# A two-layer attention encoder on eight cores: splitting keys, queries and rotated products out of their PSUM bank, and applying layer 1's norm behind its transposes

## The chip, the cores and the metric

The kernel runs on all eight NeuronCores of one Trainium2 chip. The cores do not talk to each other; each computes 128 rows of the output. The time is that of the slowest core, in device microseconds, and a comparison takes the median over runs.

## What is computed

Two layers over 1024 frames of 1024 features, all in float32.

```python
def layer_ab(x, ...):                      # layer 0
    h = rms_norm(x, norm_g); proj = h @ w_in      # q,k,v of A and B, forget logits, gate
    ya = chunked_relbias_attention(...)           # 8 heads, own chunk of 64 and 8 before, learned bias
    yb = forgetting_attention(...)                # 8 heads, causal, bias from cumsum(log_sigmoid(forget))
    return x + (concat(ya, yb) * silu(gate)) @ w_out
def layer_c(x, ...):                       # layer 1
    h = rms_norm(x, norm_g); q, k, v, gate = split(h @ w_in)
    q, k = rope(q), rope(k)                       # 16 query heads, 2 key/value heads
    y = sliding_window_sink_gqa(q, k, v, sinks)   # softmax with one sink logit per head
    return x + (y * silu(gate)) @ w_out
out = rms_norm(layer_c(layer_ab(x)), norm_f)
rms_norm(x, g) = x * rsqrt(mean(x*x) + 1e-6) * g
```

## The kernel before

Every matrix product is done three times in a split form: an operand is kept as a rounded part (`HI`) and the rest (`LO = value - HI`), and `TERMS` multiplies HI by HI, HI by LO and LO by HI. So each value that a later product reads is written twice: ScalarE (ACT) copies it to the HI tile, and VectorE (DVE) subtracts HI from the value into the LO tile. The weights are split the same way: each 512 KB half block is rounded by ACT (L626), and its LO half is subtracted by GpSimd (POOL) or, for the first block and some of the last, by DVE (L631). All three operands of that subtraction lie in SBUF.

The work is one hand-written list of items (`schedule`, L158 to L255) which every engine walks through in the same order; each engine picks the part of an item that is its own, and semaphores order the engines. Layer 0 has four windows (`KINDS = "BABA"`) of four heads by two row tiles, eight attention steps each. In a window there are "groups": a group is one projection output in one of three PSUM banks `J` (TensorE (PE) L687), either V (one row tile), Q, K or G (the gate). While the V groups of window w run, the steps (`mic`) of window w-1 are laid between them: scores, softmax, transposes, value products, and a fold.

**K and Q groups.** `dve_group` multiplies the bank by the row roots `R` into an SBUF tile `KT` (L760, L773), which frees the bank for PE (a group may start when the group three before it has been let go: L682). ACT copies halves of `KT` to `KX` or `QD` (L720, L725), DVE subtracts (L764, L778), for Q copies both parts to the other 64 partitions (L784). First scores of a window wait for the last K (L989).

**G groups.** ACT takes the tanh (L730), DVE adds one and multiplies by the bank (L789) and multiplies by half the root (L792).

**The seam between the layers.** Rows of x are added to the output projection in `X1` (L798, L801). For each of two row tiles the item `square` sums squares on ACT (L894), `rms` finds the root (a Sqrt on ACT, L902, and five small DVE operations, L913 to L921) and writes the normed row to `HN1` with the weights `GB1` (L934), and `norm1` transposes it (PE L941) through the two banks `T`, which ACT and DVE empty as HI and LO (L946, L950). A transpose into a bank waits until its previous use has its LO part. Tile 1 goes first, tile 0 later, between the first projections of layer 1 (`KV`, `Q1`, `G1`).

**Layer 1.** `dve_rope` multiplies a group by cosines into `QR` (L1148) and by sines into an SBUF tile `QS` (L1151), adds them (L1159), PE transposes the sum (item `rot`), ACT and DVE split it (L1183, L1190), and the keys are copied to the other half (L1197). Eight pairs of heads (`mic1`) follow: scores (L1208), row maxima (L1254), exponentials (L1238), the sum of the softmax with the sink (L1262), transposes, LO of the probabilities (L950), a reciprocal (L1266), values (L1228), and the gated result (L1280), among the last projections.

**The forget chain.** In window 0, DVE subtracts the two parts of the log (L1534), PE transposes it in the middle of the K groups (L1335), and the scan on DVE, a store and two broadcasting loads give the bias of the first scores.

## Time and profile before

| | us |
|---|---|
| median of three runs | 461.42 (460.85 to 465.1) |
| the profiled execution | 463.29 |
| its span on the slowest core (core 2) | 461.5 |
| spans of the eight cores | 445.6 to 461.5 |

The profile is of the slowest core. Its page gives the busy time of each engine, with PE at 400.4 us and DVE at 304.9 us; the waits view names who waited for whom; the view by form gives the mean of one shape of an instruction; the timeline gives single ones. A busy PE also covers matmuls that run at the lower of its two clocks, 1.2 against 2.4 GHz; the column PEclk gives the granted clock as a share of the full one.

### The profile page before, as it was taken

How to read it: one execution, taken by the hardware profiler on the slowest of the kernel's cores; microseconds unless marked ns; L12 is line 12 of the kernel's file. 1: busy time of each engine (PE TensorE's matmuls, PEld its weight loads, DVE VectorE, ACT ScalarE, POOL GpSimd, SP SyncE). 2: the span in 40 equal slices, each digit the busy share in tenths (PEclk: the TensorE clock that was granted, in tenths of full speed). 3: DMA queues.
4: the chain of work that ended last, by engine and by line, in shares of the span. 5: the costliest groups of instructions: out<-in, count | busy, mean ns of one | idle time of the engine just before them, and what ended most of it. 6: DMA issues, size and time to landing. Idle time of an engine off the chain costs nothing.

```text
span 461.5 us, 7197 instructions; the slowest of 8 cores (445.6 to 461.5 us)
## 1 busy us (share of the span) xinstructions
PE 400.4 (87%) x2654; PEld 371.3 (80%) x2654; DVE 304.9 (66%) x677; ACT 226.0 (49%) x423; POOL 176.9 (38%) x136
## 2 busy tenths in 40 slices
PE   6788996989989999969999998976879897687673
PEld 4678984889989999968899998975768787687562
DVE  3696668466766556662346775676665988879965
...
GB/s 213 320 332 158 183 1 0 171 152 47 1 109 109 91 111 19 1 182 92 0 126 102 48 2 125 109 108 133 286 129 29 320 236 147 253 20 92 2 0 45
DMA packets 16258, 53.14 MB, mean 115 GB/s; under 512 B 1872, under 2 KB 3920, under 8 KB 16224
## 3 DMA queue, kind: packets, MB, share of 16 engines
...
q10 hardware_dynamic: 144, 0.02, 0.0%
...
## 4 chain that ended last, share of the span: by engine, by line
PE 65%; DVE 15%; DMA 8%; issue 6%; ACT 3%; SPq 1%; POOL 1%; DVEq 0%; ACTq 0%; POOLq 0%
PE J L687 46%; PE T L941 6%; PE S L989 5%; PE PV L1010 4%; DMA X<-in_x_rows 4%; DMA xt<-in_xt 2%; DVE rinv L1262 2%; DVE hT L875 2%; DMA BIAS_B<-cum_forget 1%; PE PV L1022 1%; DVE L L1254 1%; SPq L621 1%; DVE Y L1280 1%; DMA cum_forget<-fl 1%; DVE QD L784 1%
## 5 line engine op out<-in xcount | busy, mean ns | idle before, releaser
L631 POOL TENSOR_TENSOR W<-WRAW,W 128x1024 fp32r<-128x1024 f32 x45 | 111.7, 2502 | 127.4 <-ACT W L626 127.1
L687 PE MATMUL J<-W,hT 128*128 128x256 f32 x912 | 127.8, 297 | 1.5 <-DVE X L801 1.1
L687 PEld LDWEIGHTS J<-W,hT 128*128 128x128 f32 x912 | 119.5, 202 | 2.1 <-DVE X L801 1.3
L687 PE MATMUL J<-hT,W 128*128 128x512 f32 (+2 forms) x576 | 103.8, 340 | 0.0
L687 PEld LDWEIGHTS J<-hT,W 128*128 128x128 f32 x576 | 92.7, 195 | 7.9
L946 ACT ACTIVATE PT<-T 128x512 fp32r<-128x512 f32 (+1 forms) x72 | 33.6, 512 | 67.4 <-PE T L941 67.4
L626 ACT ACTIVATE W<-WRAW 128x1024 fp32r<-128x1024 f32 x48 | 49.1, 1052 | 0.3
L764 DVE TENSOR_TENSOR KX<-KT,KX 64x512 fp32r<-64x512 f32 (+1 forms) x32 | 31.8, 994 | 20.5 <-ACT KX L720 20.3
L950 DVE TENSOR_TENSOR PT<-T,PT 128x512 fp32r<-128x512 f32 (+1 forms) x72 | 39.1, 581 | 8.1 <-ACT PT L946 7.8
L720 ACT ACTIVATE KX<-KT 64x512 fp32r<-64x512 f32 (+1 forms) x32 | 18.0, 562 | 51.9 <-DVE KT L760 51.7
L687 PE MATMUL J<-WR,yT 128*128 128x512 f32 x144 | 39.2, 419 | 0.3 <-DVE yT L950 0.3
L687 PE MATMUL J<-WVF,hT 128*128 128x264 f32 x192 | 28.1, 309 | 9.9 <-DVE hT L875 6.6
L687 PEld LDWEIGHTS J<-WVF,hT 128*128 128x128 f32 x192 | 26.6, 210 | 11.6 <-DVE hT L875 7.7
L941 PE MATMUL T<-identR,L 128*128 128x128 f32 x232 | 34.0, 284 | 2.1 <-DVE yT L950 2.1
L1027 ACT ACTIVATE L<-L,negm 128x640 f32<-128x640 f32 (+2 forms) x32 | 30.9, 964 | 10.2 <-DVE negm L1055 10.1
L989 PE MATMUL S<-KX,QD 128*128 128x384 f32 (+2 forms) x128 | 30.6, 359 | 5.3 <-DVE nmpart L1055 2.8
L631 POOL TENSOR_TENSOR WR<-WRRAW,WR 128x1024 fp32r<-128x1024 f32 x11 | 26.7, 2424 | 20.0 <-ACT WR L626 19.9
L687 PEld LDWEIGHTS J<-WR,yT 128*128 128x128 f32 x144 | 27.6, 201 | 6.1 <-DVE yT L950 0.7
L941 PEld LDWEIGHTS T<-identR,L 128*128 128x128 f32 x232 | 27.1, 146 | 3.0 <-issue 2.3
L1117 POOL COPY BIAS_A<-farc 128x256 f32<-128x256 f32 x16 | 6.5, 406 | 59.3 <-DVE negm L1055 58.8
L989 PEld LDWEIGHTS S<-KX,QD 128*128 128x128 f32 x128 | 21.8, 192 | 8.2 <-DVE nmpart L1055 3.2
L1124 POOL TENSOR_TENSOR BIAS_A<-SMALL,HK 128x384 f32<-128x384 f32 x12 | 10.5, 878 | 28.1 <-DMA HK<-in_ext_bias 28.1
...
## 6 DMA issues: line engine op xcount, KB each, us to landing
...
```

The source lines that it names most:

```text
L626: nc.scalar.activation(parts[HI], raw, ACT.Copy).then_inc(s_wh[h], 1)
L631: eng.tensor_tensor(parts[LO], raw, parts[HI].bitcast(F32), ALU.subtract)\
L687: mm = nc.tensor.matmul(J[gr.g % 3][:, 0:width(gr)], lhsT, rhs, start=(m == 0), stop=(m == per - 1))
L720: ins = nc.scalar.activation(KX[own(h), gr.i // 2 * 2 + h, token_range(gr)], KT[own(h), 0:width(gr)], ACT.Copy)
L764: ins = nc.vector.tensor_tensor(KX[other(h), head, tok], KT[own(h), 0:width(gr)], KX[own(h), head, tok].bitcast(F32), ALU.subtract)
L941: mm = nc.tensor.transpose(T[use % 2][:, P * n:P * n + P], source, ident)
L946: nc.scalar.activation(out_hi, columns, ACT.Copy).then_inc(s_hi, 1)
L950: nc.vector.tensor_tensor(out_lo, columns, hi.bitcast(F32), ALU.subtract).then_inc(s_lo, 1)
L989: mm = nc.tensor.matmul(o, QD[:, hl, h, P * i:P * i + P], KX[:, h, P * (k0 + j0):P * (k0 + j0 + nj)], start=(hl == HI), stop=(hl == LO and ...
L1010: mm = nc.tensor.matmul(PV[:, 0:2 * P], values, PT[c % 2][:, :, P * t:P * t + P], start=(j0 + t == 0), stop=(j0 + t == nk - 1))
L1027: nc.scalar.activation(L[:, s % 2, 0:P * nk], L[:, s % 2, 0:P * nk], ACT.Exp, bias=negm[:, s % 4, 0:1], scale=-1.0, accum_out=rs[:, s % 4, ...
L1124: ins = nc.gpsimd.tensor_tensor(bias[:, 2 * P:EXT].rearrange("p (t k) -> p t k", t=3), pads, table[:, ::-1].rearrange("p (t k) -> p t k", ...
```

## The change

- **K and Q groups**: the product with the roots is written back to its own PSUM bank. ACT and DVE split from there, and the bank is let go only after the last subtraction. For Q, ACT writes HI to both halves of the partitions (four copies instead of two) and DVE writes LO to both (four subtractions instead of two and two copies). `KT` is gone.
- **G groups**: ACT adds one and multiplies by half the root in a second activation; DVE keeps one multiplication.
- **Rope**: the sine products go to the unused half of the PSUM bank, two instructions for all heads instead of one for each head; the root of the row is multiplied in. The other half of the keys is split from PSUM too, by two more ACT copies and two more DVE subtractions for each tile.
- **Layer 1's norm**: `HN1` and `GB1` (and its 512 KB load) are gone. `norm1` transposes `X1` itself. The norm weights, now columns of `SMALL`, are applied per 128 columns as ACT and DVE empty the `T` banks: eight of each per tile instead of two of each. The root comes in later: in rope, in V (`rsh1`), in the gates, and as `root1` in the sum of the softmax, which becomes two one-column operations instead of one two-column operation. `rms` moves behind `norm1`, for tile 1 behind step 8, for tile 0 behind `queries(1)`.
- **The root's chain** has four DVE operations instead of five for one column (six instead of five for two).

```diff
-    items += a[:1] + [("rms", 1), ("mic", w, 8)] + a[1:] + [("norm1", 1), ("mic", w, 9)]
+    items += a[:1] + [("norm1", 1), ("mic", w, 8), ("rms", 1)] + a[1:] + [("mic", w, 9)]
     items += group("KV", 0, 1, True, False) + [("y", 0, late)] + queries(0) + [("rot", 0)]
-    items += out_late(0) + [("square", 0), ("rms", 0)]
-    items += gates(0) + [("rot", 1)] + queries(1) + [("norm1", 0)] + gates(1) + [("rot", 2)]
+    items += out_late(0) + [("square", 0)]
+    items += gates(0) + [("norm1", 0), ("rot", 1)] + queries(1) + [("rms", 0)] + gates(1) + [("rot", 2)]
     items += group("KV", 0, 0, False, True)
...
-                                               KT[own(h), 0:width(gr)], ACT.Copy)
+                                               j[own(h), 0:width(gr)], ACT.Copy)
...
-                    ins = nc.scalar.activation(QD[own(h), HI, 2 * gr.i + h, :], KT[own(h), 0:QT], ACT.Copy)
+                    for rows in (own(h), other(h)):
+                        ins = nc.scalar.activation(QD[rows, HI, 2 * gr.i + h, :], j[own(h), 0:QT], ACT.Copy)
...
-                ins = nc.scalar.activation(SG[:, gr.i, :], j[:, 0:CB], ACT.Tanh, scale=rsh[:, gr.i:gr.i + 1])
+                half = rsh[:, gr.i:gr.i + 1]
+                nc.scalar.activation(SG[:, gr.i, :], j[:, 0:CB], ACT.Tanh, scale=half).then_inc(s_tanh, 1)
+                act.wait_ge(s_tanh, OWN * gr.n + gr.i + 1)
+                ins = nc.scalar.activation(SG[:, gr.i, :], SG[:, gr.i, :], ACT.Identity, bias=half, scale=half)
...
-                nc.vector.tensor_tensor(KT[:, 0:width(gr)], j[:, 0:width(gr)], R[:, tok], ALU.mult).then_inc(s_j, 1)
+                nc.vector.tensor_tensor(j[:, 0:width(gr)], j[:, 0:width(gr)], R[:, tok], ALU.mult).then_inc(s_kq, 1)
                 dve.wait_ge(s_jhi, gr.e + 1)
                 for h in range(2):
                     head = gr.i // 2 * 2 + h
-                    ins = nc.vector.tensor_tensor(KX[other(h), head, tok], KT[own(h), 0:width(gr)],
+                    ins = nc.vector.tensor_tensor(KX[other(h), head, tok], j[own(h), 0:width(gr)],
                                                   KX[own(h), head, tok].bitcast(F32), ALU.subtract)
-                ins.then_inc(s_kx, 1)
...
-                nc.vector.scalar_tensor_tensor(KT[:, 0:QT], j[:, 0:QT], -0.125, R[:, P * T0:SEQ],
-                                               ALU.mult, ALU.mult).then_inc(s_j, 1)
+                nc.vector.scalar_tensor_tensor(j[:, 0:QT], j[:, 0:QT], -0.125, R[:, P * T0:SEQ],
+                                               ALU.mult, ALU.mult).then_inc(s_kq, 1)
                 dve.wait_ge(s_jhi, gr.e + 1)
                 for h in range(2):
                     head = 2 * gr.i + h
-                    ins = nc.vector.tensor_tensor(QD[own(h), LO, head, :], KT[own(h), 0:QT],
-                                                  QD[own(h), HI, head, :].bitcast(F32), ALU.subtract)
-                ins.then_inc(s_ql, 1)
-                dve.wait_ge(s_ql, OWN * gr.n + gr.i + 1)
-                for h in range(2):
-                    head = 2 * gr.i + h
-                    ins = nc.vector.tensor_copy(QD[other(h), :, head, :], QD[own(h), :, head, :])
-                ins.then_inc(s_qd, 1)
-                return
+                    for rows in (own(h), other(h)):
+                        ins = nc.vector.tensor_tensor(QD[rows, LO, head, :], j[own(h), 0:QT],
+                                                      QD[own(h), HI, head, :].bitcast(F32), ALU.subtract)
             elif gr.what == "G":
-                half = slice(gr.i, gr.i + 1)
-                nc.vector.scalar_tensor_tensor(SG[:, gr.i, :], SG[:, gr.i, :], 1.0, j[:, 0:CB],
-                                               ALU.add, ALU.mult).then_inc(s_j, 1)
-                dve.wait_ge(s_j, gr.g + 1)
-                nc.vector.tensor_scalar(SG[:, gr.i, :], SG[:, gr.i, :], rsh[:, half], None, ALU.mult)
-                return
+                ins = nc.vector.tensor_tensor(SG[:, gr.i, :], j[:, 0:CB], SG[:, gr.i, :], ALU.mult)
...
-            nc.vector.tensor_tensor(nt1[:, a], r0[:, a], r0[:, a], ALU.mult).then_inc(s_norm, 1)
-            dve.wait_ge(s_norm, 5 * batch + 2)
-            nc.vector.tensor_tensor(nt2[:, a], nt1[:, a], var[:, a], ALU.mult).then_inc(s_norm, 1)
+            each = [slice(n, n + 1) for n in range(a.start, a.stop)]
+            for n in each:
+                ins = nc.vector.tensor_scalar(nt1[:, n], r0[:, n], r0[:, n], var[:, n], ALU.mult, ALU.mult)
+            ins.then_inc(s_norm, 2)
             dve.wait_ge(s_norm, 5 * batch + 3)
-            nc.vector.tensor_scalar(nt1[:, a], nt2[:, a], -0.5, 1.5, ALU.mult, ALU.add).then_inc(s_norm, 1)
+            nc.vector.tensor_scalar(nt1[:, a], nt1[:, a], -0.5, 1.5, ALU.mult, ALU.add).then_inc(s_norm, 1)
             dve.wait_ge(s_norm, 5 * batch + 4)
-            nc.vector.tensor_tensor(rstd[:, a], r0[:, a], nt1[:, a], ALU.mult).then_inc(s_norm, 1)
+            for n in each:
+                ins = nc.vector.tensor_scalar(rstd[:, n], r0[:, n], nt1[:, n], None, ALU.mult)
...
-            sources = [HN1[:, t, P * k:P * k + P] for k in range(4 * c, 4 * c + 4)]
+            sources = [X1[:, t, P * k:P * k + P] for k in range(4 * c, 4 * c + 4)]
...
+            root = rstd[:, OWN - 1 - gr.i:OWN - gr.i]
...
-            nc.vector.tensor_tensor(qr[:, 0:n].rearrange("p (h d) -> p h d", h=heads),
-                                    rows.rearrange("p (h d) -> p h d", h=heads), cos, ALU.mult)
-            for h in range(heads):
-                ins = nc.vector.tensor_tensor(QS[:, HD * h:HD * h + HD].rearrange("p (s d) -> p s d", s=2),
-                                              halves[:, h, ::-1, :], sin, ALU.mult)
-            if gr.what == "Q1":
-                ins.then_inc(s_j, 1)
-                dve.wait_ge(s_j, gr.g + 1)
-            else:
-                ins.then_inc(s_qr, 1)
-                dve.wait_ge(s_qr, OWN - gr.i)
-            nc.vector.tensor_tensor(qr[:, 0:n], qr[:, 0:n], QS[:, 0:n], ALU.add).then_inc(s_rope, 1)
+            parts = turned.rearrange("p (h s d) -> p h s d", h=heads, s=2)
+            nc.vector.scalar_tensor_tensor(qr[:, 0:n].rearrange("p (h d) -> p h d", h=heads),
+                                           rows.rearrange("p (h d) -> p h d", h=heads), root, cos,
+                                           ALU.mult, ALU.mult)
+            for s in range(2):
+                ins = nc.vector.scalar_tensor_tensor(parts[:, :, s, :], halves[:, :, 1 - s, :], root,
+                                                     sin[:, s:s + 1, :].broadcast_to((P, heads, HD // 2)),
+                                                     ALU.mult, ALU.mult)
+            ins.then_inc(s_qr, 1)
+            dve.wait_ge(s_qr, unit + 1)
+            return nc.vector.tensor_tensor(qr[:, 0:n], turned, qr[:, 0:n], ALU.add)
...
+                if UNITS[unit].what == "KV":
+                    ins = nc.scalar.activation(repeated(unit, h)[HI], columns, ACT.Copy)
...
+                if UNITS[unit].what == "KV":
+                    ins = nc.vector.tensor_tensor(repeated(unit, h)[LO], columns, hi.bitcast(F32), ALU.subtract)
...
-            nc.vector.tensor_tensor(rinv[:, p % 4, :], rs[:, p % 4, :], es[:, p % 4, :], ALU.add).then_inc(s_tot, 1)
+            for h in range(2):
+                ins = nc.vector.tensor_scalar(rinv[:, p % 4, h:h + 1], rs[:, p % 4, h:h + 1], es[:, p % 4, h:h + 1],
+                                              root1[:, 0:1], ALU.add, ALU.mult)
+            ins.then_inc(s_tot, 1)
...
-                        pe.wait_ge(s_hn, OWN - item[1])
+                        pe.wait_ge(s_j, late_done[item[1]])
...
-                            act_hi(use, parts[HI], four(use))
+                            act.wait_ge(s_tr, use + 1)
+                            for k in range(4):
+                                ins = nc.scalar.activation(parts[HI][:, k, :], four(use)[:, k, :], ACT.Copy,
+                                                           scale=g1[:, 4 * c + k:4 * c + k + 1])
+                            ins.then_inc(s_hi, 1)
...
-                            dve_lo(use, parts[LO], four(use), parts[HI])
+                            dve.wait_ge(s_hi, use + 1)
+                            for k in range(4):
+                                ins = nc.vector.scalar_tensor_tensor(parts[LO][:, k, :], four(use)[:, k, :],
+                                                                     g1[:, 4 * c + k:4 * c + k + 1],
+                                                                     parts[HI][:, k, :].bitcast(F32),
+                                                                     ALU.mult, ALU.subtract)
+                            ins.then_inc(s_lo, 1)
...
-                        dve.wait_ge(s_tail, 64)
-                        scaled(NT + OWN - 1 - i, HN1[:, i, :], X1[:, i, :], GB1[:])
+                        nc.vector.tensor_scalar(rsh1[:, i:i + 1], rstd[:, a], 0.5, None, ALU.mult).then_inc(s_rsh1, 1)
+                        if i == OWN - 1:
+                            nc.vector.tensor_scalar(root1[:], var[:, a], rstd[:, a], None, ALU.mult)\
+                                .then_inc(s_root1, 1)
+                            dve.wait_ge(s_root1, 1)
+                        dve.wait_ge(s_rsh1, OWN - i)
...
-                            sp.dma_start(GB1[:], bass.AP(norm_1.tensor, norm_1.offset, [[0, P], [1, DM]]))\
-                                .then_inc(s_tail, 16)
```

PE at the first `norm1`, before: `L` is a row of probabilities (step 8 of the last window), `PV` are value products and a fold, `WR` is the output projection, `HN` the normed row.

```order
L1022 MATMUL PV<-foldI,ysum 128x64
L1010 MATMUL PV<-PT_123,VA 128x256 x3
L1010 MATMUL PV<-PT_124,VA 128x256 x2
L941 MATMUL T<-identR,L 128x128 x5
L687 MATMUL J<-WR_81,yT 128x512 x3
L687 MATMUL J<-WR_85,yT 128x512 x6
L1022 MATMUL PV<-foldI,ysum 128x64
L941 MATMUL T<-identR,HN_61 128x128 x8
L1010 MATMUL PV<-PT_123,VA 128x256 x3
L1010 MATMUL PV<-PT_124,VA 128x256 x2
```

The same stretch now, with `X` in place of `HN`:

```order
L1009 MATMUL PV<-foldI,ysum 128x64
L928 MATMUL T<-identR,X_50 128x128 x8
L997 MATMUL PV<-PT_121,VA 128x256 x3
L997 MATMUL PV<-PT_122,VA 128x256 x2
L928 MATMUL T<-identR,L 128x128 x5
L686 MATMUL J<-WR_80,yT 128x512 x3
L686 MATMUL J<-WR_84,yT 128x512 x6
L1009 MATMUL PV<-foldI,ysum 128x64
L997 MATMUL PV<-PT_121,VA 128x256 x3
L997 MATMUL PV<-PT_122,VA 128x256 x2
```

The eight transposes have moved ahead of step 8 (value products, transposes of `L`) and of the second half of the projection.

DVE at the first Q group of window 1, before (`QD` is the query tile, `ysum` and `YT` belong to the steps of window 0):

```order
L1082 SCALAR_TENSOR_TENSOR YT<-PV,rinv,SG 128x64
L773 SCALAR_TENSOR_TENSOR KT<-J,R 128x256
L778 TENSOR_TENSOR QD<-KT,QD 64x256 x2
L784 COPY QD<-QD 64x2x256 x2
L1072 TENSOR_REDUCE ysum<-PV 128x128
L1082 SCALAR_TENSOR_TENSOR YT<-PV,rinv,SG 128x64
```

and now:

```order
L1069 SCALAR_TENSOR_TENSOR YT<-PV,rinv,SG 128x64
L775 SCALAR_TENSOR_TENSOR J<-J,R 128x256
L781 TENSOR_TENSOR QD<-J,QD 64x256 x4
L1059 TENSOR_REDUCE ysum<-PV 128x128
L1069 SCALAR_TENSOR_TENSOR YT<-PV,rinv,SG 128x64
```

The order stays. `KT` is gone, and four subtractions that read the bank stand where two subtractions and two copies within SBUF stood.

ACT from the sum of squares of tile 0 on, before (`SG` are the gates, `QZ` queries, `hT` the transposed row, `W` weight halves):

```order
L894 ACTIVATE HN_61,ss<-X_50 128x1024
L902 ACTIVATE sd<-var 128x1
L734 ACT_TABLE_LOAD
L734 ACTIVATE SG_0_54<-J 128x256
L626 ACTIVATE W_67<-WRAW_74 128x1024
L1183 ACTIVATE QZ_0_113<-T 64x2x128 x2
L626 ACTIVATE W_67<-WRAW_74 128x1024
L626 ACTIVATE W_66<-WRAW_73 128x1024
L946 ACTIVATE hT_52<-T 128x512 x2
L734 ACTIVATE SG_1_55<-J 128x256
```

and now:

```order
L884 ACTIVATE WASTE,ss<-X_50 128x1024
L742 ACT_TABLE_LOAD
L742 ACTIVATE SG_0_54<-J,rsh_144 128x256
L625 ACTIVATE W_66<-WRAW_73 128x1024
L1414 ACTIVATE hT_52<-T,SMALL 128x128 x8
L1174 ACTIVATE QZ_0_111<-T 64x2x128 x2
L625 ACTIVATE W_66<-WRAW_73 128x1024
L625 ACTIVATE W_65<-WRAW_72 128x1024
L892 ACT_TABLE_LOAD
L892 ACTIVATE sd<-var 128x1
L742 ACT_TABLE_LOAD
L742 ACTIVATE SG_1_55<-J,rsh_144 128x256
```

Eight short activations stand for two, now ahead of `QZ`, and between the two gates there is a Sqrt with two more loads of an activation table; one Sqrt stood ahead of the first gate.

## Rows read from the trace of the kernel before

**Rows 1.** The page: busy time of each engine, share of the span, instructions.

```profile
PE 400.4 (87%) x2654; PEld 371.3 (80%) x2654; DVE 304.9 (66%) x677; ACT 226.0 (49%) x423; POOL 176.9 (38%) x136
```

**Rows 2.** The waits, PE alone: line waited for, total us, times, longest.

```profile
PE T L941 <- DVE Y L1280: 6.1, 2, 4.2
PE PV L1022 <- DVE ysum L1072: 5.5, 4, 3.1
PE S L1335 <- DVE fe L1534: 4.1, 1, 4.1
...
PE S L989 <- issue: 2.5, 1, 2.5
```

**Rows 3.** Groups by form, DVE: count, busy us, mean ns, idle before.

```profile
L950 DVE TENSOR_TENSOR PT<-T,PT 128x512 fp32r<-128x512 f32 x32 | 21.3, 685 | 6.2 <-ACT PT L946 5.9
L764 DVE TENSOR_TENSOR KX<-KT,KX 64x352 fp32r<-64x352 f32 x16 | 16.6, 1040 | 8.7 <-ACT KX L720 8.6
...
L1262 DVE TENSOR_TENSOR rinv<-rs,es 128x2 f32<-128x2 f32 x8 | 9.0, 1127 | 0.0
...
L1197 DVE CAST KX<-KX 64x256 fp32r<-64x256 f32 x4 | 7.0, 1754 | 0.1
```

**Rows 4.** The timeline near 18 and 44 us: start, duration, engine, instruction.

```profile
17.53 2.79 POOL L881 TENSOR_TENSOR xt<-xt,SMALL 128x1024 f32<-128x1024 f32 x1 [2.45 <-DMA xt<-in_xt]
...
18.48 0.14 DVE L928 TENSOR_SCALAR var<-ss 128x1 f32<-128x1 f32 x1
...
18.86 1.48 DVE L915 TENSOR_TENSOR nt<-r 128x1 f32<-128x1 f32 x1
...
41.15 4.92 POOL L631 TENSOR_TENSOR W<-WRAW,W 128x1024 fp32r<-128x1024 f32 x2 [6.35 <-ACT W L626]
...
44.76 1.33 DVE L928 TENSOR_SCALAR var<-ss 128x2 f32<-128x2 f32 x1 [2.40 <-ACT XN L840]
```

**Rows 5.** The timeline of DVE in window 0, second and third K group.

```profile
66.50 5.14 DVE L764 TENSOR_TENSOR KX<-KT,KX 64x512 fp32r<-64x512 f32 x2 [1.34 <-ACT KX L720]
71.68 2.25 DVE L1534 TENSOR_TENSOR fe<-fz,fa 128x64 f32<-128x64 f32 x1
```

**Rows 6.** Window 2's first Q group, in the timeline.

```profile
204.34 2.94 DVE L784 CAST QD<-QD 64x512 fp32r<-64x512 f32 x2
```

**Rows 7.** Stretches: us, PE, PEld, DVE, ACT, POOL busy, PEclk, DMA share, GB/s.

```profile
376.00:404.00 28.00, 20.63 (x128) 19.48 (x128) 22.86 (x42) 13.54 (x22) 15.95 (x7) 0.77 0.63 233
...
204.00:216.00 12.00, 8.89 (x36) 7.64 (x35) 5.95 (x10) 2.27 (x4) 4.85 (x2) 0.72 0.39 144
```

**Rows 8.** Groups by form: a quarter bank, 64-row halves, and a table load.

```profile
L1183 ACT ACTIVATE QZ<-T 64x256 fp32r<-64x256 f32 x8 | 3.0, 371 | 0.0
...
L732 ACT ACTIVATE V<-J 128x128 fp32r<-128x128 f32 x2 | 0.6, 277 | 1.8 <-PE J L687 1.8
L1190 DVE SCALAR_TENSOR_TENSOR QZ<-T,QZ 64x256 fp32r<-64x256 f32 x8 | 3.4, 422 | 2.2 <-ACT QZ L1183 2.1
L816 DVE SCALAR_TENSOR_TENSOR V<-J,V 128x128 fp32r<-128x128 f32 x2 | 0.6, 278 | 0.0
L734 ACT ACT_TABLE_LOAD x1 | 1.3, 1283 | 0.0
```

**Rows 9.** The timeline at the residual's landing, and the stretch ahead of it.

```profile
336.96 0.69 DVE L798 TENSOR_TENSOR X<-J,X 128x512 f32<-128x512 f32 x1 [3.87 <-DMA X<-in_x_rows]
...
332.00:336.00 4.00, 3.29 (x11) 2.77 (x12) 1.08 (x3) 4.00 (x7) 3.62 (x8) 0.63 1.02 413
```

**Rows 10.** The timeline among the pairs of layer 1.

```profile
410.97 2.47 DVE L1159 TENSOR_TENSOR QR<-QR,QS 128x256 f32<-128x256 f32 x1
...
435.23 2.38 POOL L631 TENSOR_TENSOR WR<-WRRAW,WR 128x1024 fp32r<-128x1024 f32 x1 [3.32 <-ACT WR L626]
435.32 2.31 DVE L1262 TENSOR_TENSOR rinv<-rs,es 128x2 f32<-128x2 f32 x1
...
438.22 2.58 DVE L1280 SCALAR_TENSOR_TENSOR Y<-ysum,rinv,SG 128x64 f32<-128x64 f32 x2
```

83 lines of the change are left out of this document (37 added, 46 removed).

## The prediction

> **What bounds the kernel now.** The page first [rows 1]: PE is busy for 400.4 of 461.5 us, DVE for 304.9, so PE's order of work sets the time and some 61 us of it are waits. The waits of PE alone come next [rows 2]: the largest that come from one cause are DVE's, 6.1 us in two waits for the gated rows `Y`, 5.5 for `ysum`, 4.1 in a single wait for `fe`, 2.5 ahead of a window's first scores. So the third view is what DVE does for so long, by form [rows 3]. There the reader is to compare forms of one size. A subtraction of 512 columns that reads PSUM takes 0.685 us in the mean of 32. The keys' subtraction of only 352 columns, whose inputs both lie in SBUF, takes 1.04; a sum of two columns takes 1.13; a copy of 256 columns 1.75. Size does not explain these.
>
> The timeline does [rows 4]. While POOL runs an operation from 17.53 to 20.32, DVE's one-column `tensor_scalar` takes 0.14, its one-column `tensor_tensor` with SBUF inputs 1.48 and ends at 20.34. At 44.76 a *two*-column `tensor_scalar` takes 1.33 and ends at 46.09, when POOL's run from 41.15 ends (46.07). So DVE stands still until POOL is done when it needs two streams from SBUF (two tensors, or a one-input operation on an even count), and does not when it reads one column or reads PSUM. POOL is busy for 38% of the span, mostly with weight halves of 2.4 us. The Trainium skill says this in "SBUF — State Buffer", section Who interferes with whom: a DVE instruction with two SBUF inputs contends with a GpSimd instruction that reads SBUF, and whoever comes second blocks until the other is done; the trace agrees, with 1.48 us that end at POOL's end.
>
> PE's clock is the other cost. After a long wait PE runs at the lower level (1.2 GHz) for a while: the 12 us from 204 have a mean of 0.72, the 28 us from 376 of 0.77 [rows 7]. A wait that goes can give this back too.
>
> The profiled execution took 463.3 us, 1.8 around its span, and 1.9 over the median of 461.4. I sum against 463.3 and take 1.9 off at the end.
>
> **The change, term by term.**
>
> *The forget chain in window 0.* The second K group's two subtractions take 5.14 us [rows 5]; from PSUM they are two of 0.685, so 3.8 less. The subtraction for `fe` behind them has two SBUF inputs still and takes 2.25, most of it a wait for POOL. It would start at 67.9 and end by 70.1 if it waits as long again. PE begins to wait for it at 69.9 (4.1 us, rows 2), so 0.2 remain. The scan, the store and the loads for the first scores hang on the same chain and move with it. I take −3.5, ends −2.5 (a second POOL operation gets ahead) and −5.1 (the slower clock behind the wait goes too).
>
> *Q groups.* `ysum` stands behind each window's first Q group on DVE, PE's fold waits for `ysum`. ACT now makes four copies of 64 rows, two more at 0.37 [rows 8], and DVE waits for them: +0.74. DVE then makes four subtractions at 0.42, 1.69. In window 2 it had two (0.84) and the copies within SBUF, which took 2.94 under POOL [rows 6]: 3.78, so 3.78 − 1.69 − 0.74 = −1.4 (ends 0 and −1.4). In windows 1 and 3 the copies met POOL little; there ACT's 0.74 is bare, less what small meetings cost: +0.6 for both (0.3 to 1.5). In window 0 K matmuls follow and hide it.
>
> *Clock behind window 2.* 12 us at 0.72 is 3.4 us lost. The wait there shrinks from 3.1 to 1.7; whether that keeps the clock up no row shows, so half: −1.7 (0 to −3.4).
>
> *K groups.* Eight subtractions a window from 1.04 to under 0.6 are 4 us of DVE. In windows 0 to 2 PE has other work, nothing. In window 3, PE's 2.5 ahead of the scores (the row says issue; L989 waits for `KX`) go: −2.5 (−1 to −2.5). The bank is now held through the split as well, by two ACT copies and two subtractions, but its next use is two groups of 24 matmuls later: nothing while DVE is in time; the cover ends if DVE is over 3 us late. G groups: ACT's extra 0.4 is under the same cover.
>
> *The residual.* `X1` lands with `GB1` in flight, and DVE waits 3.87 for it [rows 9]. 512 KB less at 413 GB/s is 1.3 us if they share evenly, nothing if X was ahead: −0.6.
>
> *The seam, tile 1.* PE transposes into both banks before step 8, whose own transposes need them back. ACT's four of 0.28 and DVE's four of 0.28 [rows 8] give the first bank back 2.3 us after its transposes, the second 1.1 later. PE has 1.3 of its own work meanwhile, so it waits 1.0 and then 0.8, and 0.4 more since the fold behind is no longer covered: +2.2 (0 to +3.6, or with a fall of the clock +7).
>
> *The seam, tile 0, to the first scores.* In the 28 us from 376 PE is busy for 20.6 and its clock is 0.77 [rows 7]: 7.4 idle and up to 6.4 lost to the clock. The idle time is waits for DVE: for `X1` and the scores behind copies of the keys, 1.75 each and now 0.28 from PSUM; for `HN1` (gone); for rope's sum, now from PSUM. New are a wait for the `T` bank behind ACT's gate, a weight half and the eight short ones (about 3.0), and 1.4 ahead of the scores. 7.4 − 4.4 = 3.0, and a third of the clock's loss, 2.0: −5.0 (−1 to −8). Two table loads more, 1.28 each [rows 8], fall where ACT waits for matmuls of the gates.
>
> *The pairs of layer 1.* The sum of two columns becomes two of one column, 8 × 1.13 to 8 × 0.4. But `Y` (L1280) has two SBUF inputs and comes 1.2 us later, under the same POOL operation. At 435.3 [rows 10] the sum ended at 437.6, `Y` at 440.8, held by a second POOL operation. Now the sum ends at 435.7, LO at 436.7, `Y` waits to 437.6 and ends at 438.1: 2.7 earlier, and PE waits for exactly this [rows 2]. Of the 9.0 us of these sums [rows 3] the other three long ones hold some 6 (four of the eight took 0.15 in the trace); since `Y` then waits under the same operation about a third comes back, 2.1. Rope's sum of 2.47 [rows 10] falls to 0.43, 2.0. Sum 6.8; less 4 × 0.27 (0.42 against 0.15) for pairs that met nobody, less 1.7 for `Y` meeting POOL anew: −4.0 (0 to −7).
>
> *Root chain.* One operation of 0.16 less at the very end, and 1.48 becomes 0.15 at the start, where the next subtraction takes over half of the wait: −0.5.
>
> Sum: −3.5 −1.4 +0.6 −1.7 −2.5 −0.6 +2.2 −5.0 −4.0 −0.5 = −16.4. 463.3 − 16.4 = 446.9, on the median's scale **445.0 us**.
>
> **Rivals.**
>
> *The wait only moves (0.20).* POOL's operations are not fewer, and `fe`, `Y` and DVE's own weight halves still take two inputs. If each frees itself only to meet the next POOL operation, the pairs give 0, the chain −2.5, the clock nothing: 463.3 −2.5 −1.4 +0.6 −2.5 +2.2 −5.0 −0.5 = 454.2, so 452. For it: L1280's 2.58. Against: at most two such operations follow a freed one.
>
> *One-column operations block too (0.06).* Then L1251 waits as L1262 did and the pairs keep rope's 2.0 alone: 448.9, so 447. Against stand 0.14 and the rest of rows 4. The Trainium skill has it in the same section: `copy`, `cast` and `tensor_scalar` can all take the pair of ports when they go from SBUF to SBUF. By it the new operations, all `tensor_scalar`, would gain nothing; the trace shows it for two columns, and not for one.
>
> *Full return of the clock (0.10).* If no wait is long enough to bring it down at 204 and 376: 1.7 + 4.4 more, 439.
>
> *PSUM does not help (0.03).* If one SBUF input sufficed to block, only the seam's 3 us remain, 459. Against: 32 samples with a mean of 0.685.
>
> *Slower: the seam chokes on the `T` banks (0.04).* Sixteen short activations cost ACT 16 × 0.28 − 4 × 0.6 = 2.1 and the loads 2.6, all between PE's transposes and its next. If they are on the path, with weight halves (1.05) ahead of them, tile 1 costs 3.6 and a fall of the clock 3.4, tile 0 gives nothing but takes 4.7 and 3.4: +15. It decides once the seam costs more than the 8 or so that the other stages save at their low ends: 463.3 + 15 − 8 = 470, so 468. Against: ACT is busy for 13.5 of the 28 us.
>
> **From these to the numbers.** The forecast and what lies close to it has 0.57. A change of under 1%, 4.6 us, can hardly be told from none here. The last two rivals and the poor end of the first give 0.06 within 1% and 0.03 slower; the rest, 0.91, is faster. The range is 436 (the clock returns, the pairs at their good end) to 457 (the wait moves and the seam costs 3.6 and more).
>
> **What would show it.** K's subtractions at 0.69 and 0.52 with no spread; L1251 at 0.15 to 0.2 each; `fe`'s wait on PE under 1 us; no `issue` wait ahead of window 3's scores; a new wait on PE for L1521 at the first `norm1` of 1.5 to 2.5 us; L1271 sometimes over 1.5 us; DVE's busy time near 265. Wrong would be: K's subtractions as long as before, or new waits for ACT of over 8 us in the seam.

## The result, and the profile after

The changed kernel is faster: 0.9701 of the time before, 95% interval 0.9662 to 0.9741, so 13.8 us of 461.4 are gone where 16.4 were forecast. (Two of its six runs, at 481 us, were disturbed and are left out of the ratio; the others took 446.95 to 450.97.) The profiled execution took 450.97 us. First its page, the line of busy times, for [rows 1]:

```profile
PE 396.6 (88%) x2654; PEld 368.8 (82%) x2654; DVE 265.2 (59%) x680; ACT 240.5 (54%) x465; POOL 170.5 (38%) x136
```

DVE is busy for 40 us less; PE, with the same 2654 matmuls, for 4. The waits of PE alone (line waited for, total us, times, longest), for [rows 2]:

```profile
PE PV L1009 <- DVE ysum L1059: 6.0, 4, 1.8
...
PE T L928 <- DVE hT L1521: 5.5, 3, 3.6
PE T L928 <- DVE yT L937: 4.7, 1, 4.7
...
PE T L928 <- DVE V L807: 1.8, 1, 1.8
...
PE T L928 <- DVE Y L1271: 0.9, 1, 0.9
...
PE S L1326 <- DVE fe L1535: 0.2, 1, 0.2
```

The wait for `Y` fell from 6.1 to 0.9, the one for `fe` from 4.1 to 0.2, the `issue` wait is gone. New are 5.5 for `hT`, the short operations of the seam. DVE's groups by form (count, busy us, mean ns, idle before), for [rows 3]:

```profile
L770 DVE TENSOR_TENSOR KX<-J,KX 64x512 fp32r<-64x512 f32 x16 | 11.0, 689 | 10.7 <-ACT KX L722 10.6
L770 DVE TENSOR_TENSOR KX<-J,KX 64x352 fp32r<-64x352 f32 x16 | 8.4, 522 | 8.1 <-ACT KX L722 8.0
L1271 DVE SCALAR_TENSOR_TENSOR Y<-ysum,rinv,SG 128x64 f32<-128x64 f32 x16 | 5.0, 353 | 0.1
...
L1251 DVE TENSOR_SCALAR rinv<-rs,es,root 128x1 f32<-128x1 f32 x16 | 3.6, 266 | 0.0
L1535 DVE TENSOR_TENSOR fe<-fz,fa 128x64 f32<-128x64 f32 x1 | 2.2, 2199 | 0.0
```

The keys' 352 columns take 0.52 instead of 1.04. The sum has no spread either, which the view of its single line shows (min, median, max in ns):

```profile
L1251 DVE TENSOR_SCALAR rinv<-rs,es,root x16: 264/265/269, 402.0 to 432.2; 128x1 f32<-128x1 f32 x16
```

Ten of these 16 ran wholly inside one of POOL's weight subtractions; on all eight cores 72 of 128 did, and they took 262 to 270 ns.

The chain in window 0, DVE in the timeline (start, duration), for [rows 5]: the two subtractions take 1.39 instead of 5.14, and `fe` behind them still 2.20.

```profile
65.28 1.39 DVE L770 TENSOR_TENSOR KX<-J,KX 64x512 fp32r<-64x512 f32 x2 [1.26 <-ACT KX L722]
66.70 2.20 DVE L1535 TENSOR_TENSOR fe<-fz,fa 128x64 f32<-128x64 f32 x1
```

**Stage by stage.** The slowest core before was core 2, now it is core 7, and single cores differ by up to 16 us. So I cut each core's span at the same places of PE's timeline and take the mean of the eight: the first scores of windows 0, 1 and 2 (L976, before L989), the first matmul with the output weights `WR`, the first transpose of `QR`, the first scores of layer 1 (L1196), the last transposes of `Y`. For core 7 three of these stretches read, as in [rows 7], (us, PE, PEld, DVE, ACT, POOL busy, PEclk, DMA share, GB/s):

```profile
316.05:368.77 52.72, 43.07 (x238) 36.99 (x237) 31.33 (x82) 25.70 (x50) 22.80 (x22) 0.90 0.45 158
368.77:396.64 27.87, 21.48 (x148) 20.30 (x147) 16.87 (x46) 20.92 (x38) 18.69 (x9) 0.89 0.66 228
396.64:438.03 41.39, 36.41 (x244) 33.53 (x244) 30.94 (x107) 27.40 (x73) 22.84 (x10) 0.91 0.15 52
```

| stretch, mean of 8 cores, us | before | after | difference | forecast |
|---|---|---|---|---|
| start to first scores (root chain, forget chain) | 86.6 | 83.1 | −3.4 | −4.0 |
| window 0's steps | 73.3 | 72.9 | −0.4 | +0.3 |
| window 1's steps, window 2's Q groups | 78.2 | 75.2 | −3.1 | −3.1 |
| to `WR` (windows 2, 3, K groups) | 83.6 | 81.9 | −1.6 | −2.2 |
| `WR` to first `QR` (X1, seam tile 1) | 45.2 | 47.9 | +2.7 | +1.6 |
| `QR` to layer 1's scores (seam tile 0) | 29.6 | 27.8 | −1.8 | −5.0 |
| the pairs | 46.1 | 41.2 | −4.8 | −4.0 |
| the end | 11.1 | 11.1 | 0 | 0 |
| whole span | 453.6 | 441.2 | −12.4 | −16.4 |

In the forecast's column the root chain (−0.5) stands with the first row and the +0.6 of the Q groups is halved over windows 1 and 3. A mean of the same stretch differs from run to run by up to 2 us where nothing in it was changed: `WR` to `QR` took 45.2 to 47.3 in five kernels with the old seam, the start 86.3 to 87.8 in four, the pairs 46.1 and 47.3 in two; others, such as the seam's tile 0 (29.2 to 29.6 in four), hardly move. So +2.7 in the row of `WR` is rather +1.7, the step between the means of these five and of three kernels with the new seam (47.6 to 47.9). Of the eight rows seven are within 1.1 of the forecast, which is less than this noise for some; the seam's tile 0 is off by 3.2, which is more.

### The profile page after: what moved, and what is told of

Its sections match the earlier page's. It is cut to its first block, busy times and chain, and to the rows that moved or that the text cites. A ratio compares the mean times of both kernels' runs of the same rounds, so it can differ in the third digit from the quotient of the medians.

```text
span 449.2 us, 7229 instructions; the slowest of 8 cores (435.4 to 449.2 us)
## 1 busy us (share of the span) xinstructions
PE 396.6 (88%) x2654; PEld 368.8 (82%) x2654; DVE 265.2 (59%) x680; ACT 240.5 (54%) x465; POOL 170.5 (38%) x136
## 4 chain that ended last, share of the span: by engine, by line
PE 62%; DVE 14%; DMA 9%; ACT 7%; issue 4%; SPq 2%; DVEq 0%; ACTq 0%
PE J L686 44%; PE T L928 6%; PE PV L997 4%; PE S L976 4%; DMA X<-in_x_rows 4%; DMA HK<-in_c_square 3%; SPq L620 2%; DVE hT L865 1%; DMA BIAS_B<-cum_forget 1%; PE PV L1216 1%; PE PV L1009 1%; DMA cum_forget<-fl 1%; ACT W L625 1%; DVE W L630 1%; DVE QD L781 1%
## 5 line engine op out<-in xcount | busy, mean ns | idle before, releaser
L630 POOL TENSOR_TENSOR W<-WRAW,W 128x1024 fp32r<-128x1024 f32 x45 | 108.8, 2437 | 128.9 <-ACT W L625 128.4
L686 PE MATMUL J<-W,hT 128*128 128x256 f32 x912 | 125.7, 294 | 0.0
L686 PEld LDWEIGHTS J<-W,hT 128*128 128x128 f32 x912 | 117.7, 199 | 0.2
L686 PE MATMUL J<-hT,W 128*128 128x512 f32 (+2 forms) x576 | 102.1, 336 | 0.0
L686 PEld LDWEIGHTS J<-hT,W 128*128 128x128 f32 x576 | 91.4, 192 | 7.5
L928 PE MATMUL T<-identR,L 128*128 128x128 f32 x232 | 35.0, 289 | 6.8 <-DVE yT L937 4.7
L686 PE MATMUL J<-WR,yT 128*128 128x512 f32 x144 | 40.3, 428 | 0.5 <-DVE yT L937 0.5
L722 ACT ACTIVATE KX<-J 64x512 fp32r<-64x512 f32 (+1 forms) x32 | 16.8, 526 | 43.2 <-DVE J L766 43.0
L686 PE MATMUL J<-WVF,hT 128*128 128x264 f32 x192 | 27.6, 309 | 9.5 <-DVE hT L865 7.5
L976 PE MATMUL S<-KX,QD 128*128 128x384 f32 (+2 forms) x128 | 30.6, 359 | 5.6 <-DVE nmpart L1042 5.5
L686 PEld LDWEIGHTS J<-WVF,hT 128*128 128x128 f32 x192 | 26.6, 211 | 10.7 <-DVE hT L865 8.1
L770 DVE TENSOR_TENSOR KX<-J,KX 64x512 fp32r<-64x512 f32 (+1 forms) x32 | 19.4, 605 | 18.8 <-ACT KX L722 18.6
L976 PEld LDWEIGHTS S<-KX,QD 128*128 128x128 f32 x128 | 22.1, 194 | 8.4 <-DVE nmpart L1042 5.9
L781 DVE TENSOR_TENSOR QD<-J,QD 64x256 fp32r<-64x256 f32 x32 | 13.5, 422 | 13.6 <-ACT QD L728 13.2
```

The source lines that it names most:

```text
L630: eng.tensor_tensor(parts[LO], raw, parts[HI].bitcast(F32), ALU.subtract)\
L686: mm = nc.tensor.matmul(J[gr.g % 3][:, 0:width(gr)], lhsT, rhs, start=(m == 0), stop=(m == per - 1))
L722: ins = nc.scalar.activation(KX[own(h), gr.i // 2 * 2 + h, token_range(gr)], j[own(h), 0:width(gr)], ACT.Copy)
L770: ins = nc.vector.tensor_tensor(KX[other(h), head, tok], j[own(h), 0:width(gr)], KX[own(h), head, tok].bitcast(F32), ALU.subtract)
L781: ins = nc.vector.tensor_tensor(QD[rows, LO, head, :], j[own(h), 0:QT], QD[own(h), HI, head, :].bitcast(F32), ALU.subtract)
L928: mm = nc.tensor.transpose(T[use % 2][:, P * n:P * n + P], source, ident)
```

## Experiments

Theories: POOL's reads hold DVE's instructions with two SBUF inputs, and the change gains by freeing them; against it, that the change gains by fewer instructions and shorter chains, or that a freed instruction meets the next hold. From the first results on, a second question: what keeps the seam's gain back.

**Keys and queries alone.** The kernel before with `KT` gone and nothing else:

```diff
-                nc.vector.tensor_tensor(KT[:, 0:width(gr)], j[:, 0:width(gr)], R[:, tok], ALU.mult).then_inc(s_j, 1)
+                nc.vector.tensor_tensor(j[:, 0:width(gr)], j[:, 0:width(gr)], R[:, tok], ALU.mult).then_inc(s_kq, 1)
```

> The kernel before with the keys' and queries' split out of PSUM alone. Lock theory (DVE's instructions with two SBUF inputs stood still under POOL's operations): the subtractions of keys take 0.69 and 0.52 with no spread, PE's wait for fe falls from 4.1 to under 0.5, its wait for ysum in window 2 from 3.1 to 1.8, the issue wait ahead of window 3's scores goes. Stage by stage from the mean of the eight cores: start to first scores -3.2, window 2 -3.0, window 3 and the stretch to the output projection -1.6, together -7.5 to -8, so a ratio near 0.983. Rival, the wait only moves: the freed instructions meet the next POOL operation and the sum is -4 or less, ratio 0.991 or above. In either case the layers' seam and the pairs of layer 1 keep their lengths.

Measured: 0.9832 (0.979 to 0.9874). Subtractions 0.688 and 0.522; PE's wait for `fe` 0.2, for `ysum` in window 2 1.85, no `issue` wait ahead of window 3's scores, each as expected. Start to first scores −5.3 (3.2 were expected), window 1's steps with window 2's Q groups −2.7, the rest to `WR` −1.4. The theory holds; this part is more than half of the change's gain.

**The sum of the softmax alone.**

```diff
-            nc.vector.tensor_tensor(rinv[:, p % 4, :], rs[:, p % 4, :], es[:, p % 4, :], ALU.add).then_inc(s_tot, 1)
+            for h in range(2):
+                ins = nc.vector.tensor_scalar(rinv[:, p % 4, h:h + 1], rs[:, p % 4, h:h + 1], es[:, p % 4, h:h + 1],
+                                              None, ALU.add)
+            ins.then_inc(s_tot, 1)
```

> The kernel before with only the sum of the softmax (two columns, two SBUF inputs) as two one-column tensor_scalar operations. Lock theory with a free one-column form: each takes 0.15 to 0.25 with no spread instead of 1.13 in the mean, the gated rows behind it come under the same POOL operation about a third of the time, and the stretch of the pairs shortens by 2 to 3 of its 46 us: ratio 0.994 to 0.996. Rival, one-column operations block as well: means near 1 us, no change. Rival, the wait only moves to the gated rows: the sum is short and the gated rows take 1.5 us and more, no change in time.

Measured: 0.9848 (0.9793 to 0.9903), the pairs 40.3 us, 5.7 less: twice what was expected of an edit of a few lines. PE's idle time in the pairs fell from 8.0 to 4.7 in the mean of the cores, its granted clock rose from 0.87 to 0.92, and PE's busy time fell by 2.4 with it. `Y` (L1283) did not take over the hold: 0.380 in the mean against 0.42. The single line, against 148 to 2308 before:

```profile
L1263 DVE TENSOR_SCALAR rinv<-rs,es x16: 203/206/207, 407.9 to 437.3; 128x1 f32<-128x1 f32 x16
```

On all eight cores 80 of 128 of these sums ran wholly inside a weight subtraction of POOL, and took 201 to 213 ns.

**The same, as two one-column sums of two tensors.** The same edit with `tensor_tensor`, so that only the kind of instruction differs.

> The kernel before with the softmax sum as two one-column tensor_tensor operations, against the run with two one-column tensor_scalar operations (0.205 each, no spread, ratio 0.985). Theory that two tensor inputs block at any width: the mean is 0.5 us and more for the two together over 0.3, some single ones take 1.5 to 2.3, the pairs take 45 to 47 and the ratio is 0.995 to 1.003. Rival, the width decides (one column never blocks): 0.15 to 0.2 each, the pairs 40.3, ratio 0.985.

Measured: 1.0042 (1.0003 to 1.0082), the pairs 48.6, both a little above what was expected. On core 0:

```profile
L1263 DVE TENSOR_TENSOR rinv<-rs,es x16: 147/152/2285, 406.3 to 441.4; 128x1 f32<-128x1 f32 x16
```

So it is not the width that frees the sum. Two tensor inputs are held at one column as at two; the same sum with one of them as a scalar operand was not held in any of 128.

**POOL's reads of the weights left out, before and after.** The LO halves that POOL makes are zeroed and not subtracted, so the results lack them. POOL's few other reads, of `x` and of the bias, stay.

```diff
+            if eng is pool:
+                eng.memset(parts[LO].bitcast(F32), 0.0).then_inc(s_w[splits_lo(n, h)], 1)
+                return
```

> The kernel before with POOL's subtractions of the weights' LO halves left out (POOL writes zeros there instead, which reads nothing from SBUF), so its results lack those LO parts. Lock theory: the keys' subtraction of 352 columns falls from 1.04 to about 0.45, the copies of 256 columns from 1.75 to 0.3 to 0.6, the two-column sum from 1.13 to 0.15, and the kernel gains about what the change gained, 10 to 14 us. Rival, DVE is slow for the shape or the operands and not for POOL: these forms keep their means within 0.1.

> The changed kernel with POOL's subtractions left out in the same way. Lock theory: little is left to free, 1 to 5 us under the changed kernel (the gated rows, fe, DVE's own weight halves), and against the kernel before with the same left out it is within 3 us, either sign: the change's gain is gone when POOL's reads are. Rival, the change gains by fewer instructions and shorter chains: the two kernels without POOL's subtractions stand 8 us and more apart, as the two with them.

Measured, against the kernel before: 0.9398 (0.9344 to 0.9453) and 0.9604 (0.9553 to 0.9655). In the kernel before, with DVE's forms, operands and order untouched (groups by form):

```profile
L767 DVE TENSOR_TENSOR KX<-KT,KX 64x352 fp32r<-64x352 f32 x16 | 8.3, 520 | 8.7 <-ACT KX L723 8.6
...
L1200 DVE CAST KX<-KX 64x256 fp32r<-64x256 f32 x4 | 2.6, 646 | 0.1
L1265 DVE TENSOR_TENSOR rinv<-rs,es 128x2 f32<-128x2 f32 x8 | 1.2, 152 | 0.0
```

They are as short as the changed kernel's that read PSUM (0.522), so PSUM is no faster here, it is only free of POOL. That settles the first question. The edit also makes POOL's operations shorter and puts zeros into the matmuls, but in the kernel before PE has no wait for a half of POOL's, and window 0's steps, where little was held, keep their 73.3 us within 0.6. Both size expectations missed: POOL's reads cost the kernel before 28 us (6.0% of 464), not 10 to 14. They cost the changed kernel some 4.5. And without them the changed kernel is *slower* than the old one, by 9: the change removes some 23 us of holding and adds 9 of its own. Where, the stretches tell (old against changed, both without POOL's reads): seam tile 0 22.6 against 27.4, pairs 38.9 against 40.9, windows 2 and 3 to `WR` 80.2 against 81.7, window 0's steps 72.8 against 73.4.

**Rope and the keys' other half alone.** The kernel before with the sine products in the bank's upper half and `KX1` split twice from PSUM (the diff of these parts above, without `root`).

> The kernel before with rope's sine products and the second half of the keys in PSUM alone. Theory: rope's sums take 0.29 and 0.43 with no spread, the copies of 1.75 are gone, the stretch from the first rotated transpose to the first scores of layer 1 falls by 2 to 3.5 of 29.6, and the pairs stay at 44 to 47 because the two-column sum still stands still there: ratio 0.991 to 0.996. Rival (the prediction's step): rope's sum from PSUM shortens the pairs by 2 as well, ratio 0.988 or under.

Measured: 0.9906 (0.9872 to 0.9941); `QR` to layer 1's scores 26.6 (−3.0), as expected. The pairs take 45.4: 0.7 under the kernel before, but 1.9 under the run with keys and queries alone, whose pairs are the same as before, so this run by itself does not decide against the rival. What speaks against it is the comparison with the softmax's sum already free: 40.3 without rope's part (the run with that sum alone) and 40.2 with it (all parts but the norm, below).

**The sum undone in the changed kernel.**

```diff
-            for h in range(2):
-                ins = nc.vector.tensor_scalar(rinv[:, p % 4, h:h + 1], rs[:, p % 4, h:h + 1], es[:, p % 4, h:h + 1],
-                                              root1[:, 0:1], ALU.add, ALU.mult)
+            nc.vector.tensor_tensor(rinv[:, p % 4, :], rs[:, p % 4, :], es[:, p % 4, :], ALU.add).then_inc(s_tot, 1)
```

> The changed kernel with the softmax sum as one two-column tensor_tensor again (the row's root left out of the sum, one factor of the output). The sum alone gave 5.7 us in the pairs in a run of its own, the whole change 4.8 there. Theory that the sum is the whole gain of the pairs: it takes 1 us and more in the mean again, the stretch of the pairs returns from 41.2 to 45 to 47, ratio 0.978 to 0.984. Rival, rope's sum from PSUM carries part of it: the stretch returns only to 42 to 44, ratio 0.972 to 0.976.

This kernel leaves one factor out of its output, the row's root. Measured: 0.9805 (0.9753 to 0.9857), the sum 0.930 in the mean, the pairs 45.3. As the first theory had it: 4.1 of the pairs' 4.8 are this one sum.

**All parts but the norm.** Keys, queries, rope and the sum changed; norm, gates, root chain and their order as before.

> The kernel before with three parts of the change and not the fourth: keys and queries split from PSUM, rope's sine products and the other half of the keys in PSUM, the softmax sum as two one-column operations; layer 1's norm (HN1, GB1 and its load, the order, two wide splits a bank) and the gates as before. Theory now: the norm part costs in the seam as much as the freed copies of keys and rope's sum give there, so without it the stretch from the first rotated transpose to layer 1's first scores falls from 29.6 to 23 to 25 (27.8 in the changed kernel; 22.6 where POOL's subtractions were left out), the pairs take 40 to 41, and the kernel is 4 to 7 us faster than the changed one: ratio 0.955 to 0.962. Rival: the norm part itself gained in the seam, and what kept it long is rope or the keys' four copies; then this is no faster than the changed kernel (0.968 to 0.975).

Measured: 0.9601 (0.9574 to 0.9629), the seam's tile 0 26.6, the pairs 40.2. The changed kernel is slower than this by 1%, so the parts that are left out here, of which the norm is the large one, cost as they stand. But the seam did not come down to 23 to 25, because PE waits 3.1 for `HN1` there.

**The roots early.** Now the changed kernel, order alone.

```diff
-    items += a[:1] + [("norm1", 1), ("mic", w, 8), ("rms", 1)] + a[1:] + [("mic", w, 9)]
+    items += a[:1] + [("norm1", 1), ("mic", w, 8)] + a[1:] + [("mic", w, 9)]
```

with `("rms", 1)` behind step 7 and `("rms", 0)` behind `("square", 0)`; in a second kernel only the latter.

> The changed kernel with both root chains moved back: rms(1) ahead of norm1(1), rms(0) right behind the sum of squares of tile 0, so that ACT needs two table loads fewer. Theory: PE's wait of 2.4 for the gated row YT behind the first norm1 falls to 0.5 (-1.9), the gate SG of gates(1) and V of the last keys come 1.3 earlier (-1.3, in PE's wait of 1.8 to 2.7 for V's LO part); against it Sqrt and its load stand 1.5 ahead of the short activations, of which at most 0.5 shows. Together -2.5 to -3.5 against the changed kernel, ratio 0.962 to 0.966. Rival: the chains are hidden and the T banks alone set the seam: no difference to the changed kernel, ratio 0.970.

> The changed kernel with only rms(0) moved back behind the sum of squares of tile 0: two table loads of 1.28 and one wait of ACT for DVE less. Theory: SG of gates(1) and V of the last keys come 1.3 earlier, PE's waits for V's LO part and for the first scores shrink by 1.0 to 1.5 in sum, ratio 0.966 to 0.968. Rival (the prediction's): the loads fall where ACT waits for matmuls anyway, no difference.

Measured: 0.9613 (0.9572 to 0.9654) with both, 0.9678 (0.9641 to 0.9716) with tile 0's alone, which the changed kernel's interval covers. Tile 1's root seems to be worth something, `WR` to `QR` 46.2 against 47.9, but the intervals of the two kernels overlap. PE's wait of 2.4 for `YT` becomes one of 0.45, though another of 1.75 for `YT` comes ahead of step 8's value products, behind the same chain on DVE. Tile 0's root shifts waits: the one for `V` falls from 1.8 to 2.7 to 0.5, those for `hT` and `KX` rise to 4.0 and 1.8, and the stretch stays at 27.6. In the mean PE's waits there fall from 7.2 to 6.3, but its clock was 0.89 against 0.93 and its busy time 0.8 longer. Two table loads less did not shorten it; expectation and rival are each half right.

**The norm late.** The changed kernel with roots and `norm1` both where the kernel before has them; the eight short operations stay.

```diff
-    items += a[:1] + [("norm1", 1), ("mic", w, 8), ("rms", 1)] + a[1:] + [("mic", w, 9)]
+    items += a[:1] + [("rms", 1), ("mic", w, 8)] + a[1:] + [("norm1", 1), ("mic", w, 9)]
...
-    items += gates(0) + [("norm1", 0), ("rot", 1)] + queries(1) + [("rms", 0)] + gates(1) + [("rot", 2)]
+    items += gates(0) + [("rot", 1)] + queries(1) + [("norm1", 0)] + gates(1) + [("rot", 2)]
```

> The changed kernel with only the order of rms and norm1 as in the kernel before: norm weights still by eight short operations a tile and engine, the transposes late again. Theory that the short operations cost wherever they stand (T banks given back 2.3 us after their transposes): PE's waits of 1.45 and 0.42 at the first norm1 turn into one ahead of the keys' projection of 1.5 to 2.5, the one of 3.6 at the second norm1 stays at 2 to 3.6; the roots are early (-2.5 to -3 as in the run with the roots moved): ratio 0.960 to 0.967. Theory that the early place is what gains: this is 2 us and more slower than the run with only the roots moved back.

Measured: 0.9523 (0.9482 to 0.9564), better than either theory had it and 1.8% under the changed kernel. Against the run with the roots early only the place of `norm1` differs, and that of tile 1's root by half a projection: `QR` to layer 1's scores 24.2 against 27.1. PE's waits on its slowest core:

```profile
PE T L928 <- DVE hT L1521: 2.3, 1, 2.3
...
PE J L686 <- DVE hT L1521: 1.4, 1, 1.4
```

instead of 3.6 and 1.9 in the changed kernel (4.0 and 0.7 with the roots early). In the stretch PE's idle time falls from 6.3 to 4.4 against the run with the roots early, and the granted clock rises from 0.92 to 0.98. The early place is what costs. This kernel is also 0.8% under the one with all parts but the norm, in intervals that do not overlap: at its old place, the new form of norm, gates and root chain gains.

**One weight half given to POOL as well.** In that kernel's timeline, the wait of 2.3 has this ahead of it on DVE:

```profile
374.17 2.40 POOL L630 TENSOR_TENSOR W<-WRAW,W 128x1024 fp32r<-128x1024 f32 x1 [0.30 <-ACT W L625]
374.36 3.29 DVE L630 TENSOR_TENSOR W<-WRAW,W 128x1024 fp32r<-128x1024 f32 x1
...
377.57 2.15 DVE L1521 SCALAR_TENSOR_TENSOR hT<-T,SMALL,hT 128x128 fp32r<-128x128 f32 x8
378.83 0.66 PE L928 MATMUL T<-identR,QR 128*128 128x128 f32 x2 [2.32 <-DVE hT L1521]
```

DVE's weight half has two SBUF inputs and is held for some two of its 3.3 us (such a half takes 1.2 elsewhere), and the LO parts of the norm stand behind it. So that one half goes to POOL: in `TAIL_LO`, which names for each of the last 17 blocks who makes its two LO halves (P is POOL, V is DVE), the tenth entry goes from `PV` to `PP`.

> The changed kernel with the order of rms and norm1 as before (that run: 0.952) and one of DVE's eight LO halves of weights, the one ahead of the second norm1's LO parts (3.3 us there, held by POOL), given to POOL. Theory: the T bank comes back 2.2 earlier, PE's wait of 2.3 for it goes to under 0.5, stretch from the first rotated transpose to layer 1's first scores 24.2 to 22 to 22.5; ratio 0.947 to 0.950. Rival: the half comes 2.4 later from POOL and PE waits for it instead (a new wait for W of 1 to 2.5): no gain or a loss.

Measured: 0.9503 (0.946 to 0.9546). PE's wait for `hT` ahead of `QR` is gone on all eight cores, the stretch takes 22.6, as long as the old kernel's without POOL's reads, at a full clock:

```profile
363.83:386.44 22.61, 19.42 (x148) 18.15 (x147) 16.11 (x45) 18.33 (x36) 21.56 (x10) 1.00 0.89 285
```

One us of the 2.3 comes back ahead of the scores (wait for `KX` 2.2 instead of 1.1). The intervals of the last two kernels overlap, so against the one with the norm late only the stretch is shown to be shorter. This kernel is faster than both the changed one and the one before: 2.0% under the changed one, 5.0% under the one before.

## Why the prediction was right or wrong

**The mechanism** was right, and without POOL's reads it is shown and not only read off rows. That an instruction is free with an input in PSUM or as a scalar operand, and that narrow is not enough, the short keys' subtractions and the pair of one-column runs show; the prediction's wording, "does not when it reads one column", was loose, though [rows 4] had the one-column `tensor_tensor` held and the bound on L1251 was right for its form. The Trainium skill, "SBUF — State Buffer", section Who interferes with whom, puts it exactly: a DVE instruction with two SBUF inputs contends with a GpSimd instruction that reads SBUF, and not with one that only writes it. The run with POOL's zeroing agrees: 56 `memset`s of 0.95 to 0.97 us in the mean, and keys' subtractions of 518 to 689 ns.

**Forget chain and root chain** (−4.0): −3.4. `fe` took 2.20 and PE waited 0.2 for it, both as worked out; on the slowest cores the clock of the stretch behind it went from 0.90 to 1.00, which was the far end of the range (core 2 before, core 7 after):

```profile
73.99:88.98 14.99, 14.99 (x92) 13.27 (x93) 10.11 (x14) 5.51 (x8) 0.00 (x0) 0.90 0.25 78
68.96:82.52 13.56, 13.56 (x93) 12.42 (x94) 9.30 (x12) 5.80 (x10) 2.19 (x1) 1.00 0.27 80
```

In the mean of the cores the wait for `fe` had been 3.5 and not 4.1, and PE's waits for the first `hT` and `WVF`, ahead of all this, were 9.7 against 8.8; in the run with keys and queries alone they were 8.3, and the stretch gained 5.3. They differ from run to run and hide the root chain's 0.5, of which the 1.48 became 0.27. Window 0's steps gave nothing back: PE's wait for the bias loaded behind the chain is 1.6 in the mean, before 1.7.

**Q groups, the clock behind window 2** (−3.1 there): −3.1. PE's wait for `ysum` fell from 3.11 to 1.85, and the mean clock of the stretch rose from 0.97 to 0.99, 1.5 us of PE's busy time. In window 3 the wait grew from 0.8 to 1.5: the bare 0.7 of ACT, as priced.

**K groups** (−2.5): −1.6 with the Q groups of window 3, and the `issue` wait is gone.

**The residual** (−0.6): not seen. DVE waits 4.56 for `X1` on the slowest core, against 3.87 [rows 9], and PE's wait behind it was 0.4 to 4.1 on the eight cores before and 0.4 to 4.7 after. The low bound was the right value.

**Seam, tile 1** (+2.2): PE waits 1.45 and 0.42 for `hT` on every core, 1.8 were forecast. But the fold behind was mis-sized: 0.4 were allowed, and PE waits up to 2.4 for `YT` (2.1 in the mean, 0.6 before), since DVE makes the root chain ahead of it and stands still for ACT's weight half, table load and Sqrt. In the timeline of the slowest core:

```profile
357.34 1.05 ACT L625 ACTIVATE W<-WRAW 128x1024 fp32r<-128x1024 f32 x1
...
358.40 1.28 ACT L892 ACT_TABLE_LOAD   x1
...
359.94 0.16 DVE L903 RECIPROCAL r<-sd 128x1 f32<-128x1 f32 x1 [1.98 <-ACT sd L892]
...
361.26 0.28 DVE L1069 SCALAR_TENSOR_TENSOR YT<-PV,rinv,SG 128x64 f32<-128x64 f32 x1
...
361.60 0.86 PE L997 MATMUL PV<-PT,VA 128*128 128x256 f32 x5 [1.11 <-DVE YT L1069]
```

The prediction counted what the moved `rms` issues on ACT, and not who stands behind it on DVE. That the waits for `YT` grew in sum by no more than the 0.4 that was allowed is luck: later in this stretch PE had waited 1.6 for another `YT`, behind a weight half of DVE's (3.42 us on the slowest core), and that wait falls to 0.4, so that all of them are 2.5 against 2.1. PE's clock fell from 0.97 to 0.94 in the mean, which is 0.9 of busy time and was priced only as an end of the range.

**Seam, tile 0** (−5.0): −1.8, the step that failed. The new waits were taken as 3.0 for the `T` bank and 1.4 ahead of the scores. They are 3.6, 1.0 to 1.8, and a third that was not foreseen, 1.8 to 2.7 for `V` (L807): ACT's copy of `V` comes some 1.4 late, behind the second gate, whose table load follows the Sqrt. The slowest core:

```profile
377.84 2.16 DVE L1521 SCALAR_TENSOR_TENSOR hT<-T,SMALL,hT 128x128 fp32r<-128x128 f32 x8 [1.56 <-ACT hT L1414]
...
379.11 0.41 PE L928 MATMUL T<-identR,QR 128*128 128x128 f32 x2 [3.58 <-DVE hT L1521]
...
386.84 1.28 ACT L742 ACT_TABLE_LOAD   x1
...
391.32 0.37 ACT L739 ACTIVATE V<-J,rsh 128x128 fp32r<-128x128 f32 x1
...
392.71 0.34 DVE L807 SCALAR_TENSOR_TENSOR V<-J,rsh,V 128x128 fp32r<-128x128 f32 x1
...
393.11 0.33 PE L928 MATMUL T<-identR,QR 128*128 128x128 f32 x1 [1.82 <-DVE V L807]
```

So "fall where ACT waits for matmuls of the gates" was wrong for the second load: it delays the gate. But taking it away alone moved most of the wait and shortened nothing; the larger cause is the place. Directly behind `norm1` the program has `rot 1`, which wants the bank that eight short activations and eight short subtractions still empty. Late, PE has 24 matmuls of a projection between. The old order with the new operations gives −5.4 for this stretch, about what was forecast for the new order. The credit for the clock (2.0) was 0.8. It had been read off the slowest core, where the whole stretch had a clock of 0.82 before, while the mean of the eight cores was 0.93, before and after:

```profile
371.40:402.25 30.85, 23.48 (x149) 21.82 (x147) 25.46 (x45) 16.10 (x26) 20.55 (x9) 0.82 0.59 212
```

**Pairs** (−4.0): −4.8, right as a sum and wrong in its parts. Rope's sum was given 2.0 of PE's time and is worth about nothing once the softmax's sum is free (40.3 with that alone, 40.2 with both); the softmax's sum was given 2.0 after its charges and is worth 4.1 to 5.7, for three reasons. `Y` hardly meets POOL (at most 1.1 for a pair, not 1.5 and more), little of the gain went back into PE's wait for `Y`, which fell from 4.3 to 1.4 in the mean, and the clock, 0.87 before and 0.93 after in the mean, returns 2.4 of busy time that the prediction priced only in two other places. L1251 itself takes 0.266, not 0.15 to 0.2.

**The rivals.** That the wait only moves is refuted in the pairs and in the forget chain; it is true of `KX`, `V` and `hT` in the seam. One-column `tensor_scalar` operations did not block, in 152 that ran inside an operation of POOL's. The same section of the Trainium skill, which the prediction set against them, says that `tensor_scalar` can enter the two-port modes when its operands meet their conditions; the prediction's "By it" left that condition out. Full return of the clock came behind window 0; behind window 2's wait it came on five of the eight cores and not on the slowest (0.72 to 0.86), close to the half that was forecast; in the seam it did not come. The rival on the slower side, the choking `T` banks, had the right place: without POOL's reads the change is 9 us slower, 4.8 of them in tile 0. It lost because with them the change gains 23 against those 9.
